# Twelve of 34 weight slabs converted in memory, the second rotary table in the first latent stage, and some evictions on VectorE in long chunks

### What does this kernel compute?

```python
def stick_breaking_attention(q, k, v):
    """q, k, v: (B, S, H, Dh). Strictly causal stick-breaking attention, 128-query blocks.
    A[t,s] = sigmoid(z_ts) * prod_{s<j<t} (1 - sigmoid(z_tj)), computed in log space."""
    S, Dh = q.shape[1], q.shape[-1]
    scale = Dh ** -0.5
    outs = []
    for i in range(S // BLOCK_Q):
        q0 = i * BLOCK_Q
        kv_len = q0 + BLOCK_Q
        qb = q[:, q0:kv_len]
        kb = k[:, :kv_len]
        vb = v[:, :kv_len]
        z = jnp.einsum('bqhd,bkhd->bhqk', qb, kb, preferred_element_type=jnp.float32) * scale
        t_idx = q0 + jnp.arange(BLOCK_Q)[:, None]
        s_idx = jnp.arange(kv_len)[None, :]
        visible = s_idx < t_idx
        log_beta = jax.nn.log_sigmoid(z)
        log_keep = jnp.where(visible, jax.nn.log_sigmoid(-z), 0.0)
        tail = lax.cumsum(log_keep, axis=3, reverse=True) - log_keep
        a = jnp.where(visible, jnp.exp(log_beta + tail), 0.0)
        outs.append(jnp.einsum('bhqk,bkhd->bqhd', a.astype(v.dtype), vb))
    return jnp.concatenate(outs, axis=1)

def mla_attention(q_nope, q_rope, k_nope, k_rope, v):
    """q_nope/k_nope (B,S,H,Dn), q_rope (B,S,H,Dr), k_rope (B,S,Dr) shared by heads, v (B,S,H,Dv).
    Causal softmax attention over 128-query blocks."""
    S = q_nope.shape[1]
    scale = MLA_QK_DIM ** -0.5
    outs = []
    for i in range(S // BLOCK_Q):
        q0 = i * BLOCK_Q
        kv_len = q0 + BLOCK_Q
        s = (jnp.einsum('bqhd,bkhd->bhqk', q_nope[:, q0:kv_len], k_nope[:, :kv_len],
                        preferred_element_type=jnp.float32)
             + jnp.einsum('bqhr,bkr->bhqk', q_rope[:, q0:kv_len], k_rope[:, :kv_len],
                          preferred_element_type=jnp.float32)) * scale
        t_idx = q0 + jnp.arange(BLOCK_Q)[:, None]
        s_idx = jnp.arange(kv_len)[None, :]
        s = jnp.where(s_idx <= t_idx, s, -jnp.inf)
        p = jax.nn.softmax(s, axis=-1)
        outs.append(jnp.einsum('bhqk,bkhd->bqhd', p.astype(v.dtype), v[:, :kv_len]))
    return jnp.concatenate(outs, axis=1)

def reference(x, positions, g_mix, w_in, g_cq, w_uq, g_ckv, w_ukv, g_sb_out, g_mla_out,
              w_out, g_ffn, w_up, conv_w, conv_b, w_down, g_final):
    B, S, _ = x.shape
    cos, sin = rope_tables(positions, MLA_ROPE_DIM)
    cos_h, sin_h = cos[:, :, None, :], sin[:, :, None, :]
    split_at = np.cumsum([SB_WIDTH, SB_WIDTH, SB_WIDTH, Q_LORA_RANK, KV_LORA_RANK])

    for l in range(DEPTH):
        h = rmsnorm(x, g_mix[l])
        p = h @ w_in[l]
        q_sb, k_sb, v_sb, c_q, c_kv, k_rope = jnp.split(p, split_at, axis=-1)

        o_sb = stick_breaking_attention(
            q_sb.reshape(B, S, SB_HEADS, SB_HEAD_DIM),
            k_sb.reshape(B, S, SB_HEADS, SB_HEAD_DIM),
            v_sb.reshape(B, S, SB_HEADS, SB_HEAD_DIM)).reshape(B, S, SB_WIDTH)

        q = (rmsnorm(c_q, g_cq[l]) @ w_uq[l]).reshape(B, S, MLA_HEADS, MLA_QK_DIM)
        q_nope, q_rope = q[..., :MLA_NOPE_DIM], q[..., MLA_NOPE_DIM:]
        q_rope = apply_rope(q_rope, cos_h, sin_h)
        kv = (rmsnorm(c_kv, g_ckv[l]) @ w_ukv[l]).reshape(B, S, MLA_HEADS, MLA_NOPE_DIM + MLA_V_DIM)
        k_nope, v_mla = kv[..., :MLA_NOPE_DIM], kv[..., MLA_NOPE_DIM:]
        k_rope = apply_rope(k_rope, cos, sin)
        o_mla = mla_attention(q_nope, q_rope, k_nope, k_rope, v_mla).reshape(B, S, MLA_WIDTH)

        o = jnp.concatenate([rmsnorm(o_sb, g_sb_out[l]), rmsnorm(o_mla, g_mla_out[l])], axis=-1)
        x = x + o @ w_out[l]

        u = rmsnorm(x, g_ffn[l]) @ w_up[l]
        u = causal_depthwise_conv(u, conv_w[l], conv_b[l])
        gate, val = u[..., :D_FF], u[..., D_FF:]
        x = x + (jax.nn.silu(gate) * val) @ w_down[l]

    return rmsnorm(x, g_final)

```

### What was edited?

It does four things. Of the 34 slabs converted from memory to memory, only the first twelve of the up projection remain so, issued at wider steps (about every ninth `sa` step of u = 0, every fifth of u = 1); up slabs 12 to 21 and all twelve down slabs take the way of a first use instead, a converting load into the ring and a store. The table of sequence 1 and the rotary key of chunk 1 (`krope`) move from the dense work beside stick-breaking attention of u = 0 to the latent attention of u = 0. Where the attention that runs beside it has T of 2 or more, the upper half of a query eviction (`qk`, i < 4) goes from ScalarE to VectorE, which then does both halves. Beside such chunks the copies of the latent query in `mB` also go to VectorE, which reads the rotary part straight from PSUM, without the float32 copy `qr`.

```diff
--- before.py
+++ after.py
@@ -131,8 +131,7 @@
     vml_d = scratch("v_ml", [NSEQ, 8, 128, NB * 65])
 
 
-    AHEAD = {"up": NJ, "dn": 12}
-    CASTS = [(group, row) for group in ("up", "dn") for row in range(AHEAD[group])]
+    CASTS = [("up", row) for row in range(12)]
 
     def sb_pieces(T):
         return [(pair, hh, kb, max(0, (kb - 4 * T) * 128))
@@ -262,9 +261,9 @@
     for u in range(NU):
         dense = y_dense(u)
         if u == 0:
-            dense.insert(dense.index(("krope", 1, 0)), ("tab", 0, 1))
+            dense.remove(("krope", 1, 0))
         ORDER += woven(x_sb(u), dense)
-        ORDER += woven(x_ml(u), y_up(u - 1) if u >= 1 else [])
+        ORDER += woven(x_ml(u), y_up(u - 1) if u >= 1 else [("tab", 0, 1), ("krope", 1, 0)])
     AFTER = len(ORDER)
     ORDER += y_tail()
 
@@ -272,6 +271,9 @@
 
         turn = {"mC": u, "qo": u + 1, "otr": u + 1, "qh": u + 1, "htr": u + 1}.get(kind, u - 1)
         light = turn < 0 or turn >= NU or seq_chunk(turn)[1] < 2
+        if kind in ("mB", "qk") and (kind != "qk" or i < 4):
+            turn = u if kind == "mB" else u - 1
+            return turn < 0 or seq_chunk(turn)[1] < 2
         return kind in ("c", "qe") or light and (kind in ("qn", "qo", "qh") or i % 2 == 0)
 
     RSTD = {"norm": "qn", "on": "qo", "hn": "qh", "en": "qe", "c": "c"}
@@ -279,7 +281,7 @@
 
 
     bk = Banks()
-    xseq, sp_c, lks_c, lkz_c, kcp_c, xn_c, gt_c, lin_c, ms_c, msv_c, rs_c = (Tally() for _ in range(11))
+    xseq, sp_c, lks_c, lkz_c, kcp_c, xn_c, gt_c, lin_c, ms_c, msv_c, rs_c, qr_c = (Tally() for _ in range(12))
     xn_slot, xn_before = {}, {}
     xn_ring = []
     TRN = {"norm": "tr", "on": "otr", "hn": "htr"}
@@ -374,7 +376,7 @@
         elif kind == "qk":
             if i % 2 == 0:
                 slab(it, "in", i // 2, (u, "qk", i + 1))
-            ybank((u, "qk", i), 2 if i < 4 else 1)
+            ybank((u, "qk", i), 2 if i < 4 and on_scalar("qk", u, i) else 1)
         elif kind == "v":
             if i == 0:
                 slab(it, "in", 4, (u, "v", 3))
@@ -389,6 +391,8 @@
             ybank((u, "mkv", i))
         elif kind == "mB":
             kcp_c.add((u, i))
+            if on_scalar(*it[:3]):
+                qr_c.add((u, i))
         elif kind == "mC":
             ybank((u, "mtr", i))
         elif kind == "op":
@@ -413,7 +417,7 @@
     NW = len(slab_end)
     first, stored, last_store = {}, [0] * WSLOTS, {}
     for n, (group, row) in enumerate(slab_src):
-        if (group, row) not in first and group not in AHEAD:
+        if (group, row) not in first and (group, row) not in CASTS:
             first[(group, row)] = n
             stored[n % WSLOTS] += 1
             last_store.setdefault(group, {})[n % WSLOTS] = stored[n % WSLOTS]
@@ -508,7 +512,7 @@
         k_qz, k_vone = sem("k_qz"), sem("k_vone")
         l_c = [sem("l_c%d" % i) for i in range(WSLOTS)]
         st_w = [sem("st_w%d" % i) for i in range(WSLOTS)]
-        st_ahead = {group: sem("st_ahead_" + group) for group in AHEAD}
+        st_ahead = sem("st_ahead")
         l_pos = [sem("l_pos%d" % i) for i in range(NSEQ)]
         l_w = [sem("l_w%d" % i) for i in range(WSLOTS)]
         l_k = [sem("l_k%d" % i) for i in range(2)]
@@ -941,16 +945,16 @@
                 elif kind == "qk":
                     key = (u, "qk", i)
                     p = banks[at[key][0]]
-                    if i < 4:
+                    if i < 4 and on_scalar(kind, u, i):
                         act.wait_ge(k_qz, 2)
                         evac(key, Qz[u % 2][0:64, 2 * i, :], p[0:64, :], SB_SCALE)
-                    elif on_scalar(kind, u, i):
+                    elif i >= 4 and on_scalar(kind, u, i):
                         act.wait_ge(st_km, 16 * u) if u else None
                         evac(key, kst[:, i - 4, :], p[:])
                 elif kind == "v" and on_scalar(kind, u, i):
                     key = (u, "v", i)
                     evac(key, vst[:, :, i * 128:(i + 1) * 128], banks[at[key][0]][:].rearrange("p (a b) -> p a b", a=4))
-                elif kind == "mB":
+                elif kind == "mB" and on_scalar(kind, u, i):
                     blk, g = divmod(i, 2)
                     m = u * 8 + i
                     s = i % 2
@@ -1151,7 +1155,12 @@
                     p = banks[at[key][0]]
                     if i < 4:
                         dve.wait_ge(k_qz, 2)
-                        evac(key, Qz[u % 2][64:128, 2 * i + 1, :], p[64:128, :], SB_SCALE)
+                        if on_scalar(kind, u, i):
+                            evac(key, Qz[u % 2][64:128, 2 * i + 1, :], p[64:128, :], SB_SCALE)
+                        else:
+                            is_full(dve, key)
+                            dve.tensor_scalar(out=Qz[u % 2][0:64, 2 * i, :], in0=p[0:64, :], scalar1=SB_SCALE, scalar2=None, op0=ALU.mult)
+                            evac(key, Qz[u % 2][64:128, 2 * i + 1, :], p[64:128, :], SB_SCALE)
                     elif not on_scalar(kind, u, i):
                         if u:
                             dve.wait_ge(st_km, 16 * u)
@@ -1175,12 +1184,22 @@
                     dve.tensor_copy(ktm[s][:, :, 0:64], kvv[:, :, 0:64]).then_inc(freed(key))
                     cosb = cos_t[b][:, 4 * T + blk, :].unsqueeze(1).unsqueeze(1).to_broadcast([128, 4, 2, 16])
                     sinb = sin_t[b][:, 4 * T + blk, :].unsqueeze(1).unsqueeze(1).to_broadcast([128, 4, 2, 16])
-                    dve.wait_ge(d_qr, m + 1)
+                    if on_scalar(kind, u, i):
+                        dve.wait_ge(d_qr, qr_c.at[(u, i)])
+                        rope = qr4
+                    else:
+                        qv = is_full(dve, (u, "mq", i))[:, 0:384].rearrange("p (h d) -> p h d", h=4)
+                        rope = qv[:, :, 64:96].rearrange("p h (t d) -> p h t d", t=2)
+                        dve.tensor_copy(qtm[s][:, :, 0:64], qv[:, :, 0:64])
                     dve.wait_ge(d_kro, u + 1)
                     if m:
                         dve.wait_ge(d_qtm, m)
-                    mul(rp4[0], qr4, cosb)
-                    own.settle(mul(rp4[1], qr4, sinb))
+                    mul(rp4[0], rope, cosb)
+                    if on_scalar(kind, u, i):
+                        own.settle(mul(rp4[1], rope, sinb))
+                    else:
+                        mul(rp4[1], rope, sinb).then_inc(freed((u, "mq", i)))
+                        is_taken(dve, (u, "mq", i))
                     mul(qtm[s][:, :, 64:80], rp[0][:, :, 0:16], rp[1][:, :, 16:32], ALU.subtract)
                     mul(qtm[s][:, :, 80:96], rp[0][:, :, 16:32], rp[1][:, :, 0:16], ALU.add).then_inc(d_qtm)
                 elif kind == "mC" and not on_scalar(kind, u, i):
@@ -1329,11 +1348,11 @@
                         pool.tensor_copy(hc[b][:, 2 * i:2 * i + 2, :], cgv[s][:, :, 512:514]).then_inc(d_hc)
                         pool.wait_ge(d_hc, u * NJ + i + 1)
                     pool.memset(cgv[s][:, :, 512:514], 0.0).then_inc(d_hz)
-                if (kind == "sa" and (u == 0 and i % 3 == 0 or u == 1 and i % 2 == 0) or kind == "ma" and u == 0 and i % 6 == 0) and ncast < len(CASTS):
+                if (kind == "sa" and (u == 0 and i % 9 == 4 or u == 1 and i % 5 == 0) or kind == "ma" and u == 0 and i % 18 == 4) and ncast < len(CASTS):
                     if ncast == 0:
                         is_full(pool, (0, "z", 0))
                     group, row = CASTS[ncast]
-                    pool.dma_start(out=W16[group][row * 128:(row + 1) * 128, 0:wcols(group, row)], in_=W32[group][row * 128:(row + 1) * 128, 0:wcols(group, row)]).then_inc(st_ahead[group], 16)
+                    pool.dma_start(out=W16[group][row * 128:(row + 1) * 128, 0:wcols(group, row)], in_=W32[group][row * 128:(row + 1) * 128, 0:wcols(group, row)]).then_inc(st_ahead, 16)
                     ncast += 1
                 done.update(ends_of(it))
                 weights()
@@ -1347,13 +1366,14 @@
                 while slots_free(done, nw):
                     group, row = slab_src[nw]
                     if first.get((group, row)) != nw:
-                        if group in AHEAD and group not in known:
-                            sp.wait_ge(st_ahead[group], 16 * AHEAD[group])
-                            known.add(group)
-                        if group not in known:
-                            for slot, n in last_store[group].items():
-                                sp.wait_ge(st_w[slot], 16 * n)
-                            known.add(group)
+                        part = (group, (group, row) in CASTS)
+                        if part not in known:
+                            if part[1]:
+                                sp.wait_ge(st_ahead, 16 * len(CASTS))
+                            else:
+                                for slot, n in last_store[group].items():
+                                    sp.wait_ge(st_w[slot], 16 * n)
+                            known.add(part)
                         slot_is_free(sp, nw)
```

### What did one profiled run look like?

How to read it: one execution, slowest core, us unless ns; L and a number is a source line. 1 busy time by engine, 2 the same in 40 slices (tenths; PEclk the granted TensorE clock), 3 DMA queues, 4 the chain that set the end, 5 groups by cost and what they waited for, 6 DMA issues and landing times.

```text
span 2740.7 us, 64711 instructions; the slowest of 8 cores (2728.6 to 2740.7 us)
## 1 busy us (share of the span) xinstructions
PE 2244.9 (82%) x17568; PEld 1400.0 (51%) x17568; DVE 1506.2 (55%) x3120; ACT 1818.5 (66%) x4040; POOL 308.6 (11%) x671
## 2 busy tenths in 40 slices
PE   4354567888998889888998889898899887898696
PEld 3232344465645664565556664465554454545445
DVE  4321334854585458745776467753566534575383
ACT  3243454577676876778777877788777888785252
POOL 2110010210021002200121002200012100011020
PEclk9677689999999999999999999999999998999798
DMA  7849557444444444244444335333244133243452
GB/s 160 191 100 147 105 99 207 127 128 149 142 136 112 163 137 137 84 128 154 148 133 116 120 111 174 109 115 106 95 132 130 47 115 118 82 127 99 141 151 87
DMA packets 125108, 346.71 MB, mean 127 GB/s; under 512 B 12800, under 2 KB 45312, under 8 KB 124288
## 3 DMA queue, kind: packets, MB, share of 16 engines
q1 hardware_dynamic: 120928, 317.55, 37.0%
q0 software_dynamic: 3840, 25.04, 7.0%
HBM read 324.12 MB, written 60.75 MB: 140 GB/s over the span
## 4 chain that ended last, share of the span: by engine, by line
PE 51%; DVE 13%; issue 12%; ACT 11%; DMA 7%; POOL 2%; SPq 1%; DVEq 1%; ACTq 1%; another core or an unknown queue 1%; POOLq 0%
PE pb L830 11%; PE pb L820 10%; DVE arena L1248 4%; DVE arena L1249 3%; PE pb L809 3%; PE pb L656 3%; PE pb L764 3%; PE pb L671 3%; PE pb L674 3%; PE pb L703 3%; POOL arena L1327 2%; ACT arena L898 2%; ACT arena L1002 2%; DMA arena<-x 2%; PE pb L723 2%
## 5 line engine op out<-in xcount | busy, mean ns | idle before, releaser
L820 PE MATMUL pb<-arena 128*128 128x512 bf16 x2816 | 662.2, 380 | 22.4 <-DVE arena L1249 19.3
L820 PEld LDWEIGHTS pb<-arena 128*128 128x128 bf16 x2816 | 258.5, 98 | 315.1 <-issue 46.0
L888 ACT ACTIVATE arena<-pb 128x512 bf16<-128x512 f32 (+3 forms) x640 | 345.8, 540 | 77.9 <-PE pb L687 74.9
L907 ACT ACTIVATE arena<-pb 128x512 bf16<-128x512 f32 (+3 forms) x640 | 313.3, 537 | 124.8 <-PE pb L723 63.2
L1037 DVE TENSOR_TENSOR arena<-arena 128x512 bf16<-128x512 bf16 (+8 forms) x1146 | 319.9, 295 | 131.2 <-PE pb L674 36.2
L1002 ACT ACTIVATE arena<-pb,arena 128x512 f32<-128x512 f32 x352 | 274.8, 781 | 176.6 <-POOL arena L1327 165.2
L879 ACT ACTIVATE arena<-pb 128x512 f32<-128x512 f32 (+3 forms) x640 | 344.0, 537 | 55.7 <-PE pb L659 36.0
L898 ACT ACTIVATE arena<-arena 128x512 bf16<-128x512 f32 (+3 forms) x640 | 368.5, 576 | 15.1 <-DVE arena L1037 12.8
L656 PE MATMUL pb<-arena 128*128 128x512 bf16 (+3 forms) x640 | 227.9, 357 | 174.8 <-ACT arena L888 163.4
L1327 POOL TENSOR_TENSOR arena<-arena 128x512 bf16<-128x512 f32 x176 | 192.0, 1091 | 1492.2 <-DVE arena L1259 1335.2
L830 PE MATMUL pb<-arena 128*128 128x256 bf16 x2816 | 336.4, 279 | 25.6 <-POOL arena L1327 22.4
(11 more groups left out here) (102 smaller groups left out, 2852.9 us busy)
## 6 DMA issues: line engine op xcount, KB each, us to landing
arena<-b_up SPq DMA_DIRECT2D x176, 512.0 KB, 4.1
arena<-b_dn SPq DMA_DIRECT2D x64, 512.0 KB, 4.4
arena<-x SPq DMA_DIRECT2D x60, 512.0 KB, 6.9
arena<-b_in SPq DMA_DIRECT2D x42, 512.0 KB, 4.9
out<-arena SPq DMA_DIRECT2D x32, 512.0 KB, 4.3
arena<-b_out SPq DMA_DIRECT2D x28, 512.0 KB, 6.2
arena<-b_dn SPq DMA_DIRECT2D x32, 384.0 KB, 5.2
b_up<-w_up POOLq DMA_DIRECT2D x22, 512.0 KB, 23.8
```

The source lines that it names most:

```text
L820: ins = pe.matmul(p[:], lhsT=wu[:, kc, part * 128:(part + 1) * 128], rhs=hF[:, kc, :], start=(kc == 0), stop=(kc == 7))
L888: act.activation(out=a_sb[k % 4][:, 0:n], in_=p[:, 0:n], func=AF.Exp).then_inc(freed((u, "c", s3)))
L907: act.activation(out=a_sb[k % 4][:, 0:n], in_=p[:, 0:n], func=AF.Exp, scale=MLA_SCALE).then_inc(freed((u, "mz", s1)))
```

### How long did it take before?

| | before |
|---|---|
| median of 3 runs (lowest to highest) | 2744.68 us (2738.93 to 2745.49) |
| profiled execution: time; span of its slowest core | 2742.47 us; 2740.7 us |
| PE, busy of the span | 2244.9 us (82%) |
| ScalarE (ACT) | 1818.5 us (66%) |
| VectorE (DVE) | 1506.2 us (55%) |
| GpSimd (POOL) | 308.6 us (11%) |
| software DMA queue: MB, share of 16 engines | 25.04, 7.0% |
| hardware DMA queue: MB, share of 16 engines | 317.55, 37.0% |
| chain that ended last: PE, DVE, issue, ACT, DMA | 51%, 13%, 12%, 11%, 7% |

### What was expected?

The prediction took the kernel from 60 to 430 us to be bound by transfers, and ScalarE to hardly idle in the longest late stages. Its terms, -55 + 15 - 8 = -48 us, gave 2697 us, range 2650 to 2738 us.

### Did it help?

The kernel now needs 1.5% less time.

| | before | after |
|---|---|---|
| median | 2742.85 us (4 runs, 2738.93 to 2745.49) | 2701.51 us (4 runs, 2700.35 to 2706.33) |
| ratio, 95% interval | | 0.9854 (0.9835 to 0.9872) |
| span of the slowest core in the profile | 2740.7 us | 2698.8 us |

The change made the kernel 41 us faster. The page of the kernel after: engines, granted clock and DMA share in 40 slices, queues, traffic, chain.

A forecast was written before the change was run, and what follows sets the result against it.

The forecast's parts named there:

- The early term: From 60 to 430 us: 22 conversions leave, 88 us of engine time, of which 55 us come off the chain.
- The give-back: Up projection of the first chunk and down projection: 22 slabs as converting loads at first use cost 15 us.
- The late term: Longest stick-breaking stages: ScalarE hardly idles; VectorE takes over some 7 us a chunk over four chunks, 8 us gained.
- The table counted as 0: Second table: it only moves between two stages in which the pipeline stalls on it either way, 0 us.
- The stated rival: Early waits are latency, only 20 us back; converting loads block the slab ring, costing 45 us: 2765 us; slower: 0.09.

### Why was the prediction right, and where its terms were off?

The forecast was 2697 us, from -55 us in the early stages, +15 us given back where the slabs are now converted, and -8 us late; 2701.5 us was measured. That the total came within 5 us is in part luck, as four errors cancel: 16.5 us more saved early, and against it 9.4 us more given back, 7.4 us less gained late, and 3.6 us in the stage that took the table. Stages here are those of a chunk of 512 tokens: stick-breaking attention with dense work beside it, then latent attention; their lengths are medians of the 8 cores.

**The main cause.** The kernel became faster because 22 conversions of weights from memory to memory left the first two stick-breaking stages, whose loads had queued beside them on the same 16 DMA engines. With all 34 conversions restored and the rest of the change kept, the kernel took 2748.6 us, 1.0023 of the kernel before (1.0006 to 1.0040), against 0.9854 with the change whole. In the stick-breaking stage of chunk 0, the wait for an x tile fell from 38.3 to 19.7 us. In the chain of waits there, on the slowest core, the pieces that are loads of the x tile and of keys, an issue by SyncE before the x load, and a wait put down to an unknown queue came to 84.8 us before; after it the last was gone, and the others came to 40.1 us.

The size of the effect follows the number of conversions issued within the stage: with 20, 19, 12, 7 and 0 of them it took 157.7, 158.0, 132.4, 108.9 and 95.8 us. That is no fixed price for one: the first 7 cost 1.9 us each, the next 5 4.7, and the next 7 3.7. The kernel before, with 20, also had the second sine and cosine table there. Their place counts as well as their number: with the same twelve conversions issued at the old, closer steps, so that all twelve fell into this stage, the kernel took 2722.4 us.

The Trainium skill, page "DMA: Bandwidth & Descriptors", section "Queues, rings and completion order", says that each DMA engine takes turns between the queues that have work for it, a packet at a time; the trace agrees with that sharing: the hardware queue's x tile arrived late while the software queue held 56.0% of the engines' time in that stage.

**The early term was right in kind and too small.** It reckoned 4.0 us of engine time for each of 22 conversions, 88 us, and took 55 us of it off the chain. The two stick-breaking stages lost 71.5 us (48.8 and 22.7). Of this 9.0 us are the table's: with the table back beside stick-breaking attention the two took 116.0 and 133.6 us, so that the conversions alone saved 62.5 us, over two thirds of the 88. The share that was taken, a good half because the chain waits for transfers about half of the time, was too small: in the stage of chunk 0 alone 13 conversions left, 52 us at the forecast's price, and with the table in place 41.7 us were saved. Both kinds of wait that the forecast put together, for transfers and for the queue that issues them, shrank there: the x tile's transfer from 22.9 to 12.1 us on the slowest core, and the time that SyncE stood in the issue of the store before it from 18.5 to 8.7 us, the median of the cores (1.5 us with no conversion in memory). GpSimd was said to wait for nothing in the early chunks; in this stage it waited 108.5 us for TensorE in three waits, and its bursts lie between them.

**The give-back was too small, and right in kind for the up slabs alone.** 15 us were forecast, 24.4 came: 10.4 us in latent attention of chunk 1, for ten up slabs, and 14.0 us in the stick-breaking stage of chunk 2, for twelve down slabs. The forecast named the mechanism, a slot of the weight ring that is free only after its store. For the up slabs it is on the chain. The chain of waits of the changed kernel in latent attention of chunk 1, summary by line:

```profile
by line: DMA b_up<-arena 28.8%; PE pb L824 21.0%; issue 11.5%; POOL arena L1346 8.0%; ACT arena L1006 7.6%; DVE arena L1267 4.8%; DVE arena L1278 3.8%; DVE arena L1268 3.6%; ACT arena L1018 2.3%; SPq L1406 1.3%; ACT arena L911 1.2%; PE pb L
```

Its DMA view in that stage:

```profile
q0 software_dynamic: 1728, 6.29, 36.2%
...
arena<-w_up POOLq DMA_DIRECT2D x10, 512.0 KB, 6.9
```

In the stick-breaking stage of chunk 2, GpSimd's wait before it may issue a converting load:

```profile
POOL arena L1303 <- DMA b_dn<-arena: 28.6, 2, 27.1
```

28.8% of the first of these stages, some 32 us, stands behind stores of up slabs. For the down slabs it is different: one converting load waited 27.1 us for a store, but no core's chain of that stage has such a wait. The longest pieces of the chain there, on the slowest core, are SyncE in the issue of a store of a down slab (L1387) and the x tile whose load it issues after it:

```profile
533.28 18.13 SPq L1387
553.09 14.20 DMA arena<-x
```

Every core's chain has the x tile there, with 9 to 18 us; on three cores it has SyncE's issue with 17 to 19 us, and on six the load of a down slab itself with 7 to 13 us. In the kernel before, no core's chain of that stage holds more than 8 us of transfers. So the 14.0 us are read from the chains as loads and issues held up beside the conversions, and not as the ring; no run parts the two. With every slab converted at first use, the 22 up slabs stretched latent attention of chunk 1 from 100.7 to 129.5 us, while the early stages fell by another 19.8 us: 2703.9 us, the same as with twelve. So between none and twelve conversions in memory the two costs balance.

**The late term failed.** The step read ScalarE as the bound of the longest stages and took 8 us for the work moved to VectorE. ScalarE was not so full: with the copies on it, it was busy for 203.7 of 246.7 us in chunk 6's stage. Measured, it was nothing: 0.9847 of the kernel before with the copies on ScalarE again, 0.9854 with them on VectorE. The two halves cancel. In the stages of chunks 4 and 5 ScalarE had room (156.5 us busy of 201.8 in chunk 4's, with the copies still on it), and the copies now stand in VectorE's queue, where TensorE waited 6.1 us for the latent query before its transposes, against 2.3 us: these stages are 3.4 and 3.6 us longer. The stages of chunks 6 and 7, with more exponentials for each piece of dense work, are 3.1 and 2.7 us shorter; the wait before the transposes is 5.2 us in chunk 6's too, but TensorE waits 4.4 us less for the exponential. The forecast had TensorE swallow the gain in the chunks of the first kind; it had not allowed for a loss there. That this loss comes from VectorE's order of work is read from those waits and not shown; no run put the copies elsewhere in the order.

**The table counted as 0, and was not.** The forecast said that the pipeline stalls on the second table wherever it stands. With 34 conversions in place its move did not shorten the stick-breaking stage of chunk 0 (158.0 against 157.7 us) and cost 7.2 us in latent attention. Once the transfers were relieved, it was worth its place: with the table back beside stick-breaking attention that stage took 116.0 us instead of 108.9, latent attention 32.6 instead of 35.6, and the kernel 0.9886 (0.9858 to 0.9915) of before instead of 0.9854. That the work of the table lay under the waits for DMA, and came to light when they went, is the plainest reading; the intervals of the two kernels overlap, while the lengths of the stick-breaking stage do not (115 to 119 us over the cores, against 103 to 113). So the step of the forecast that treated the parts of the change as separate sums was wrong here.

**The stated rival did not come.** It had only 20 us saved early and 45 us given back, 2765 us. The saving was over three times that, and the give-back, 24.4 us, about half.

### What carries over to other kernels?

A conversion in memory that nobody waits for yet is not free: count what is in flight beside it, with the issues that it holds up on the engine that starts the other transfers, in the stage where it is really issued and not where the list of work puts it, since an engine that waits seldom runs ahead. Price moving it to first use by the ring that it then passes through, where a slot must also wait for its store, and by the loads that it then meets. And where one cause hides another, as late transfers hid the table, test a part with the other parts of the change in place: alone it looks useless or harmful.

### What did the runs show of the hardware that was not expected?

A converting transfer cost less engine time into the on-chip ring than from memory to memory. In the stick-breaking stage of chunk 0 before, the software queue held 56.0% of 158 us for 10.49 MB, 8.4 us a MB; in latent attention of chunk 1 after, 36.2% of 110 us for 6.29 MB, 6.3 us a MB. For a slab of 0.52 MB that is 4.4 against 3.3 us of all 16 engines. Over the whole execution the same 25.04 MB took 25 us less (192 against 167 us), 1.1 us for each of the 22 slabs, which agrees. A part of it is the load beside it: by the medians of the 8 cores, a MB from memory to memory took 8.1 us with 20 conversions in that stage, 7.4 us with twelve and 7.1 us with seven, against 6.4 us into the ring. So with seven the difference was 0.7 us a MB, although the engines were busier in the stage with the loads into the ring (75% against 54%).

The two also differ in their packets. From memory to memory the trace counts 640 packets for 10.49 MB, 16 KB each; in latent attention of chunk 1 after, with all software transfers into the ring, 1728 for 6.29 MB, 3.6 KB each; the hardware queue's had 1.7 KB beside the former. If the engines take turns by such packets, a conversion in memory takes much the longer turns, which would also explain what the other loads pay; this is argued and not shown, as no run here changed the size of the packets.

The issue of a transfer by SyncE is not always short. The same store of latent values held SyncE for 18.5 us with 20 conversions in the stage, 13.5 us with twelve, 8.7 us with seven and 1.5 us with none (medians of the 8 cores), and what SyncE issues next starts that much later.
